# Seven-product down blocks: another order of products, evictions and copies

### What does this kernel compute?

```python
hn = rms_norm(h, norm_mlp_w[l])
h = h + jnp.square(jax.nn.relu(hn @ w_up[l])) @ w_down[l]
```

### What does the change do?

- On TensorE, D0's early part runs in the order P1 P2 P4 P5, so that the wait for L2 (`weights_ready(n, 3)`) comes after P4.
- On VectorE, E5 becomes the first of the five `st_ev` events and EC the second. P3 waits for the first event; the load of the raw ring waits for the second. E7 still waits for two events, now E5 and EC.
- In D0's iteration VectorE runs E5 of D0 first, then D1's s0 s1 L0 s2 L1 L2, then EC, E7, L3, E4. In the iterations of D1 and D2 it runs s0 s1 L0 s2 L1 L2 of the next block, then E5, EC, E7, L3, E4.
- In U3's iteration: s0 s1 L0 s2, first eviction, L1, second eviction, L2, `pair_lo`, L3.
- On ScalarE, D0's iteration keeps its order; in those of D1 and D2 the order is H0, C0, H1, H2, C1, H3.

```diff
@@ raw_free
-                    sp.wait_ge(S["st_ev"], 5 * FAST[n - 4] + 1)
+                    sp.wait_ge(S["st_ev"], 5 * FAST[n - 4] + 2)
@@ down_fast
+                    product(n, "P4", nth, g, (0, 1, 2))
                     weights_ready(n, 3)
                     product(n, "P5", nth, g, (0, 1, 2))
-                    product(n, "P4", nth, g, (0, 1, 2))
...
-                wait("st_ev", 5 * j + 2)
+                wait("st_ev", 5 * j + 1)
                 product(n, "P3", nth, g, all_)
@@ ScalarE, mlp
                             group_hi(m + 1, 1)
+                            if b:
+                                group_hi(m + 1, 2)
                             snap(m, 1)
-                            group_hi(m + 1, 2)
+                            if b == 0:
+                                group_hi(m + 1, 2)
                             group_hi(m + 1, 3)
@@ VectorE
+            def prepare_first(n):
+                block_sums(n, 0)
+                block_sums(n, 1)
+                group_lo(n, 0)
+                block_sums(n, 2)
...
                         if late:
-                            block_sums(m + 1)
+                            prepare_first(m + 1)
...
                         if late:
-                            for k in range(3):
-                                group_lo(m + 1, k)
+                            group_lo(m + 1, 1)
                         up_out(m, 1)
+                        if late:
+                            group_lo(m + 1, 2)
                         pair_lo(nth, g, i)
...
                             if b:
                                 out_part(m - 1, b - 1, 4)
+                            if b == 0:
+                                out_part(m, b, 0)
                             if b < 3:
-                                block_sums(m + 1)
-                                group_lo(m + 1, 0)
+                                prepare_first(m + 1)
+                                group_lo(m + 1, 1)
+                                group_lo(m + 1, 2)
                             else:
                                 lo(m + 1)
-                            for k in range(4):
+                            for k in range(1 if b == 0 else 0, 3):
                                 out_part(m, b, k)
-                                if b < 3 and k < 3:
-                                    group_lo(m + 1, k + 1)
+                            if b < 3:
+                                group_lo(m + 1, 3)
+                            out_part(m, b, 3)
```

More of the change, by code:

```diff
@@ L2215, in resid, with block_sums @@
                 norm_step(i, 7, j, h[:, 7, :], V(wname, woff + 7), lo_, hi_)
-            def block_sums(n):
+            def block_sums(n, k):
                 s_ = w_sum[:, n % 2]
                 x_ = quarters(raw, n).rearrange("p m (q c) -> p q m c", c=P)
[L2221 to L2227, removed]
+                if k == 0:
+                    arrived(dve, n)
+                    slot_free(dve, n)
+                    TTO(s_[:, 0:2], x_[:, 1:3], x_[:, 0:1].to_broadcast([P, 2, 4, P]), ALU.add).then_inc(S["st_sum"], 1)
+                elif k == 1:
+                    dve.wait_ge(S["st_sum"], 3 * FAST[n] + 1)
+                    TTO(s_[:, 2], s_[:, 1], x_[:, 1], ALU.add).then_inc(S["st_sum"], 1)
+                else:
+                    dve.wait_ge(S["st_sum"], 3 * FAST[n] + 2)
+                    TTO(s_[:, 3], s_[:, 2], x_[:, 3], ALU.add).then_inc(S["st_sum"], 1)
+            def prepare_first(n):
[3 more added lines that the diff above has]
+                block_sums(n, 2)
             def group_lo(n, k):
@@ L2239, in out_part @@
                 even, odd = h[:, 2 * b, :], h[:, 2 * b + 1, :]
-                if k == 0:
+                if k == 1:
                     dve.wait_ge(S["st_snap"], 2 * j + 2)
@@ L2243, in out_part @@
                     TTO(odd4, odd4, quarters(raw, n)[:, :, 0:P], ALU.add).then_inc(S["st_ev"], 1)
-                elif k == 1:
+                elif k == 0:
                     dve.wait_ge(S["st_mm"], 7 * j + PRODUCT_NO["P5"])
```

### What did one profiled run look like?

How to read it: one execution, slowest core, us unless ns; L and a number is a source line. 1 busy time by engine, 2 the same in 40 slices (tenths; PEclk the granted TensorE clock), 3 DMA queues, 4 the chain that set the end, 5 groups by cost and what they waited for, 6 DMA issues and landing times.

```text
span 2080.4 us, 32868 instructions
## 1 busy us (share of the span) xinstructions
PE 1982.6 (95%) x14050; PEld 1678.2 (81%) x14050; DVE 1315.7 (63%) x1777; ACT 839.5 (40%) x1266; POOL 129.4 (6%) x131
## 2 busy tenths in 40 slices
PE   6999888899999999999999999999999999999998
PEld 5877777678888887987988879888887677988887
DVE  5477656556568677646546576858456657685844
ACT  4233533234344334344223443534344644343432
POOL 3054000000000000001000000000002200000000
PEclk9999999999999999999999999999999999999999
DMA  7312300323522332322321223232332112323231
GB/s 233 102 61 70 119 8 10 126 88 95 104 81 81 101 120 64 122 68 82 117 82 41 70 72 121 63 122 73 118 101 85 51 62 64 119 69 122 74 102 41
DMA packets 162993, 182.12 MB, mean 88 GB/s; under 512 B 4789, under 2 KB 152261, under 8 KB 162464
## 3 DMA queue, kind: packets, MB, share of 16 engines
q1 hardware_dynamic: 159808, 168.84, 25.5%
q0 software_dynamic: 3040, 11.18, 2.6%
HBM read 172.66 MB, written 7.34 MB: 87 GB/s over the span
## 4 chain that ended last, share of the span: by engine, by line
PE 81%; DVE 11%; issue 3%; ACT 3%; DMA 1%; SPq 0%; DVEq 0%; ACTq 0%
PE M L1341 17%; PE M L1342 16%; PE M L1343 16%; PE M L1425 9%; PE X L1425 5%; PE X L594 2%; DVE raw_lo L2234 1%; PE M L1402 1%; PE M L1404 1%; PE M L1403 1%; DVE w_lo L2234 1%; PE M L594 1%; DVE w_sum L2223 1%; ACT v L1894 1%; DVE ut L2293 1%
## 5 line engine op out<-in xcount | busy, mean ns | idle before, releaser
L2165 DVE TENSOR_TENSOR w_lo<-raw,w_hi 128x2048 fp32r<-128x2048 f32 x119 | 271.5, 2281 | 118.0 <-ACT w_hi L1822 118.0
L1341 PE MATMUL M<-f,w_hi 128*128 128x512 f32 x768 | 304.5, 396 | 0.0
L1342 PE MATMUL M<-f,w_lo 128*128 128x512 f32 x768 | 303.3, 395 | 0.0
L1343 PE MATMUL M<-f,w_hi 128*128 128x512 f32 x768 | 303.2, 395 | 0.0
L1822 ACT ACTIVATE w_hi<-raw 128x2048 fp32r<-128x2048 f32 x119 | 225.3, 1893 | 178.8 <-PE M L1343 54.9
L1878 ACT ACTIVATE us<-ut 128x512 f32<-128x512 f32 x96 | 60.7, 632 | 294.0 <-DVE ut L2293 294.0
L1341 PEld LDWEIGHTS M<-f,w_hi 128*128 128x128 f32 x768 | 144.3, 188 | 35.0 <-issue 0.7
L1342 PEld LDWEIGHTS M<-f,w_lo 128*128 128x128 f32 x768 | 144.3, 188 | 34.9 <-issue 0.7
L1343 PEld LDWEIGHTS M<-f,w_hi 128*128 128x128 f32 x768 | 144.3, 188 | 34.6
L2293 DVE SCALAR_TENSOR_TENSOR ut<-M,rstd 128x512 f32<-128x512 f32 x96 | 66.0, 688 | 144.5 <-PE M L1343 140.1
L1425 PE MATMUL X<-v,w_hi 128*128 128x256 f32 x576 | 116.1, 290 | 27.3 <-DVE h L2246 23.5
(11 more groups left out here) (535 smaller groups left out, 4756.6 us busy)
## 6 DMA issues: line engine op xcount, KB each, us to landing
raw<-in_w_up_dram SPq DMA_DIRECT2D x48, 1024.0 KB, 5.4
raw<-in_w_down_dram SPq DMA_DIRECT2D x48, 1024.0 KB, 5.5
raw<-in_w_in_dram SPq DMA_DIRECT2D x13, 1024.0 KB, 5.4
raw<-in_a_w_in_dram SPq DMA_DIRECT2D x12, 1024.0 KB, 5.3
h<-in_x_dram SPq DMA_DIRECT2D x16, 256.0 KB, 10.2
raw<-in_w_mk_dram SPq DMA_DIRECT2D x4, 1024.0 KB, 5.3
raw<-in_w_mv_dram SPq DMA_DIRECT2D x4, 1024.0 KB, 5.2
raw<-in_w_out_dram SPq DMA_DIRECT2D x4, 1024.0 KB, 6.9
```

The costliest lines, as they stand in the source:

```text
L1341: mm(dst, wh, xh, start=start, stop=False)
L1342: mm(dst, wl, xh, start=False, stop=False)
L1343: return mm(dst, wh, xl, start=False, stop=stop)
L2165: TTO(w_lo[:, n % 2, :, 0:cols], raw[:, n % 4, :, 0:cols], w_hi[:, n % 2, :, 0:cols].bitcast(f32), ALU.subtract).then_inc(S["w_lo_ready"], 1)
```

### How fast was the old version?

| what | value |
|---|---|
| median of 3 runs | 2084.12 us (2082.26 to 2085.22) |
| the profiled execution, its time | 2082.32 us |
| its span | 2080.4 us |
| granted TensorE clock, mean | 0.989 |

### Did it help?

The kernel now needs 0.71% more time.

The changed kernel takes 2101.21 us (median of 4 runs, 2097.47 to 2101.99), the kernel before 2084.67 us beside it: ratio 1.0071, 95% interval 1.0045 to 1.0097. A second look (`after_again`) gave 2102.53 us and 1.0079 (1.0057 to 1.0101). So it is slower, by 16.5 and 16.1 us between the medians; 2096 was forecast, in a range to 2107.

What follows compares the result with a forecast made beforehand. TensorE, busy 95% of the span, was taken to bound the kernel. A loss of 9 x 1.03 = 9.3 us plus 3.3 for the clock made 12.6, giving a median of 2096.7, stated as 2096; range 2084 to 2107.

Steps and rivals of the forecast that it cites:

- U3 and D0: U3's iteration and D0: E5 runs right after P5, P3 has no gap, D1 starts earlier; gain 2.70 us per group.
- the moved P4: In D0, P4 ahead of the wait for L2 costs nothing, since it needs L1 alone and covers L2.
- C0's delay: pair_lo ends later in U3's iteration, so H0 and C0 follow 0.15 us later, and so do P6, C1 and P7.
- VectorE's chain: VectorE's own steps from E5 of D0 to the end of D2's s1, without a gap: 11.29 us.
- The new stall: P7 of D1 waits for C1, queued on ScalarE behind H2, which waits for D2's s1: 3.65 us per group.
- the sum: Gain in D0 against stall in D1: a net loss of 1.03 us per group, 9.3 us over nine groups.
- Later steps: After D1's P7: no further stall on TensorE through D2 and D3, and nothing that gives the loss back.
- the loads: The next U0's load waits for EC and lands 5.4 us later; neither it nor SyncE's later loads cost anything.
- The clock: TensorE's clock falls behind the stall in five of nine groups, not three, at 1.67 us each: +3.3 us.
- Faster by 24 us: Rival, chance 0.13: P3's stall goes and no other comes, 24.3 us and some 5 for the clock: 2055 to 2060.
- The clock falling in all nine groups: Rival, chance 0.14: the clock falls behind the new stall in every group, 10.0 us in place of 3.3: 2103.

Runs made afterwards that it cites:

- after_again: The changed kernel run once more with no edit: 2102.53 us, ratio 1.0079 to the kernel before.
- e3_both: The changed kernel with E5 first on VectorE in D0, D1 and D2 and C1 ahead of H2 in each: 2059.01 us, ratio 0.9877.
- e2_e5_first: The changed kernel with E5 first on VectorE in D1 and D2 too, H2 still ahead of C1: 2165.35 us, ratio 1.0387.

### Why was the prediction right, and where it was off?

- **U3 and D0.** E5 0.04 us behind P5, P3 without a gap, the moved P4 worth nothing: as worked out. From D0's start to D1's it was 732.46 to 743.44, 10.98 us, against 13.72 before: a gain of 2.74 where 2.70 was forecast. C0's delay showed as P6's gap of 0.35 for 0.23.
- **VectorE's chain.** 11.29 us from the start of D0's E5 to the end of D2's s1 were forecast; 740.04 to 751.35 is 11.31, without an idle moment. That the removed wait is only moved was shown from three sides: with C1 first it goes to P3 of D1 (3.10), with E5 alone moved in D0 it is 1.64 there, and it vanishes only when both queues are set right. One sentence of the prediction went too far there: that VectorE has no slack in D0 and D1, "so a change of order can only move its lateness elsewhere". e3_both has the same work on VectorE and no such wait; VectorE is late there, and not overloaded.
- **The new stall** was forecast at 3.65 us from the time TensorE is due. P7 was due 0.16 ahead of the end of the queue's last matmul, 749.50 - 0.16, so it was 3.48. D1's start came where it was forecast, 3.40 us behind E5 for 3.42. The difference is P2 of D1, which was said to get L1 in time, "if barely". It did not: L1 ends at 744.90, P2 was due at 744.87, and the matmul that starts P2 (the second of the two in the TensorE row of 0.59 us here; such a row of two is 0.40 elsewhere) set TensorE back by some 0.2 us:

```profile
743.68 1.22 DVE L2246 TENSOR_TENSOR raw_lo<-raw,wx 128x1024 fp32r<-128x1024 f32 x1
```

```profile
744.75 0.59 PE L1425 MATMUL M<-v,wx 128*128 128x256 f32 x2
745.18 0.28 PE L1425 MATMUL M<-v,raw_lo 128*128 128x256 f32 x1
```

This costs nothing, as P7 hangs on VectorE's chain: it starts 12.78 us behind E5, forecast and measured. So the sum holds: 1.03 us per group forecast, 1.01 measured; nine of them 9.3, measured 8.8 with the gaps filled.
- **Later steps.** P3 of D1, P7 of D2, D3 and the loads gave no wait on TensorE, as forecast. On VectorE E3 of D1 waited 0.5 to 0.6 us for P3, in the five groups in which the clock had fallen and in no other.
- **The clock is the term that was mis-sized.** "I take five: +3.3" was right in its count for the first profile and short for the second, which had eight falls; and a fall can cost more than 14 matmuls: 79 in 12 us in place of 101 is 22 x 0.119 = 2.6 us. By the matmuls missing in the nine stretches, 64 and 148 in the two profiles against 42 before, the falls cost 2.6 and 12.6 us more, in the fastest and in the slowest of four executions; by the medians with the gaps filled it is 6 to 10. This term is most of the 5 us between 2096 and 2101: the loss was 16.5 us where 12.6 was forecast, and the rest is the kernel before (2084.67 for 2084.1) and 2096.7 put down as 2096.
- **The rivals.** Faster by 24 us was the right price of the wait, and e3_both earned it, but not with this order. The clock falling in all nine groups was nearer than I gave it chance for: eight of nine in the second profile, and behind all of the 18 gaps of 3.78 us in e2_e5_first.

The rule of the Trainium skill, "TensorE: Matmul & The Clock Gate", section "Why this matters for your kernels", against long idle gaps between bursts of matmuls, agrees with eight of nine gaps of 3.3 us in one profile of the changed kernel and with five of nine in the other. The other rule I had weighed, "Perfetto Trace Analysis", section "Optimization Strategy", to make a gap's dependency start sooner, agrees with e3_both and not with the change by itself: the dependency did start sooner, and 2.61 us became 3.32 one block later.

### What carries over to other kernels?

Where the engine that feeds the bound one is itself without a gap, follow the chain of its queue to the next product that needs something behind it before counting a removed wait as won. A short operation that the bound engine waits for (0.4 us of E5, 0.4 of C1) belongs ahead of the long ones in its queue, in every block, and no operation that waits for another engine's late result should stand ahead of it. Here it took both at once: C1 first alone left a loss of 0.7%, E5 first alone made one of 3.9%. Price a gap on TensorE with the clock behind it.

### What did the hardware show that I had not expected?

- How often the clock fell behind a gap, by profiles: 0 of 9 at 1.64 us, 3 of 9 at 2.61, 8 of 9 at 3.10 (in the slowest of five executions), 5 and 8 of 9 at 3.3 (in the fastest and the slowest of four), 18 of 18 at 3.78, none with the gap filled. The same kernel gave 5 and 8; what decides it at one length of gap stays open.
- The 630 us ahead of the first group, the same work in each kernel, ended up to 6 us apart from profile to profile (642.70 and 648.41 at the first P6 in the first two, 643.28 in the changed kernel's second). What sets that stays open.
